# Feed-forward by seven products on one core: VectorE's low part and weight sums placed between the down jobs, and the last pair rounded tile by tile

### Which function is being tuned?

```python
u = rms_norm(x, P['g_pre_ff'][l])
h = jnp.square(jax.nn.relu(jnp.einsum('bsd,df->bsf', u, P['w_up'][l])))
x = x + rms_norm(jnp.einsum('bsf,fd->bsd', h, P['w_down'][l]), P['g_post_ff'][l])
```

### Which lines change?

Four things are done. First, in the down steps 1 to 6 VectorE's low part of the pair just computed is no longer the last operation of `up`, ahead of the first eviction; it is made after the eviction of job 1. Second, `sum_weights` is cut in two: t1 and t2 after job 0, t3 and t4 after job 2; in down 0 the second part of the token sums moves from job 2 to job 3. Third, the first two jobs of downs 1 to 6 are no longer interleaved. Fourth, for the last pair (down 7) the second hidden tile is squared, rounded and split before the first, each alone, and the first two jobs take their parts in the order pair 12, second tile, first tile; there is one more count of the split semaphore for each layer.

```diff
-SPLITS = FF_PLAIN + PAIRS
+SPLITS = FF_PLAIN + PAIRS + 1
 ...
                         parts = [(hidden_tile(p), 2, FF_PLAIN + p + 1) for p in (2 * d - 2, 2 * d - 1)]
+                    if d == DOWNS - 1:
+                        t = hidden_tile(PAIRS - 1)
+                        parts[1:] = [(t + 1, 1, SPLITS - 1), (t, 1, SPLITS)]
 ...
                     def job(k0, tile, count, c, ps):
+                        first = k0
+                        if d == DOWNS - 1 and k0 >= 2:
+                            k0 = 5 - k0
 ...
-                    early = [(block(b0 + e), slot()) for e in range(2)]
+                    early = range(2) if d in (0, DOWNS - 1) else range(0)
+                    blocks = [(block(b0 + e), slot()) for e in early]
                     k0 = 0
                     for tile, count, splits in parts:
                         pe.wait_ge(h_split, l * SPLITS + splits)
-                        for c, ps in early:
+                        for c, ps in blocks:
                             job(k0, tile, count, c, ps)
                         k0 += count
-                    for e in range(2, KT):
+                    for e in range(len(early), KT):
 ...
# ScalarE
                     for i in range(1, len(PRODUCTS)):
                         product_used(i)
+                        if p == PAIRS - 1 and i == 5:
+                            round_hidden(FF_PLAIN + p, H_HL[0][:, hidden_tile(p) + 1], TMP[:, 1])
 
                 def down(d):
                     if d == DOWNS - 1:
-                        round_pair(PAIRS - 1)
+                        round_hidden(SPLITS - 1, H_HL[0][:, hidden_tile(PAIRS - 1)], TMP[:, 0])
 ...
# VectorE
-                def sum_weights(p):
+                def sum_weights_1(p):
 ...
+                    v.tensor_tensor(W_SUM["t1"], b12, b11, ALU.subtract).then_inc(w_summed, 1)
+                    dve.drain()
+                    v.tensor_tensor(W_SUM["t2"], b22, W_SUM["t1"], ALU.subtract).then_inc(w_summed, 1)
+
+                def sum_weights_2(p):
+
+                    b11, b21, b12, b22 = pair_blocks(p)
+                    v.tensor_tensor(W_SUM["t3"], b22, b12, ALU.subtract).then_inc(w_summed, 1)
+                    dve.drain()
+                    v.tensor_tensor(W_SUM["t4"], b21, W_SUM["t2"], ALU.subtract).then_inc(w_summed, 1)
 ...
                 def up(p):
-                    if FF_STEPS[FF_STEPS.index(("up", p)) + 1] == ("up", p + 1):
-                        sum_weights(p + 1)
+                    before_down = FF_STEPS[FF_STEPS.index(("up", p)) + 1][0] == "down"
+                    if not before_down:
+                        sum_weights_1(p + 1)
+                        sum_weights_2(p + 1)
 ...
                     v.scalar_tensor_tensor(out=TMP[:, 1], in0=TMP[:, 1], scalar=0.0, in1=rstd[:, :],
                                            op0=ALU.max, op1=ALU.mult)
+                    if p == PAIRS - 1:
+                        dve.drain()
+                        v.tensor_tensor(TMP[:, 1], TMP[:, 1], TMP[:, 1], ALU.mult).then_inc(h_squared, 1)
                     products(p, 7)
 ...
-                    v.tensor_tensor(TMP, TMP, TMP, ALU.mult).then_inc(h_squared, 1)
-                    low_hidden(FF_PLAIN + p, hidden_tile(p), 2, TMP)
+                    t = hidden_tile(p)
+                    if p == PAIRS - 1:
+                        v.tensor_tensor(TMP[:, 0], TMP[:, 0], TMP[:, 0], ALU.mult).then_inc(h_squared, 1)
+                        low_hidden(FF_PLAIN + p, t + 1, 1, TMP[:, 1:2])
+                        low_hidden(FF_PLAIN + p + 1, t, 1, TMP[:, 0:1])
+                    else:
+                        v.tensor_tensor(TMP, TMP, TMP, ALU.mult).then_inc(h_squared, 1)
+                        if not before_down:
+                            low_hidden(FF_PLAIN + p, t, 2, TMP)
 
                 def down(d):
-                    following = FF_STEPS[FF_STEPS.index(("down", d)) + 1:][:1]
+                    following = [p for kind, p in FF_STEPS[FF_STEPS.index(("down", d)) + 1:][:1]]
                     for e in range(KT):
 ...
-                        if e == 0 and following:
-                            sum_weights(following[0][1])
+                        if e == 0:
+                            for p in following:
+                                sum_weights_1(p)
+                        if e == 2:
+                            for p in following:
+                                sum_weights_2(p)
+                        if e == 1 and 0 < d < DOWNS - 1:
+                            low_hidden(FF_PLAIN + 2 * d, hidden_tile(2 * d), 2, TMP)
                         if d == 0:
                             if e == 1:
                                 sum_tokens_1()
-                            if e == 2:
+                            if e == 3:
                                 sum_tokens_2()
```

More of the change, by code:

```diff
@@ L839, in job @@
                                                    x[:, tile + k, so:so + nn],
-                                                   start=(k0 + k == 0 and w is w_hi and x is H_HL[0]),
-                                                   stop=(k0 + k == 3 and w is w_lo))
-                        if k0 + count == 4:
+                                                   start=(first + k == 0 and w is w_hi and x is H_HL[0]),
+                                                   stop=(first + k == 3 and w is w_lo))
+                        if first + count == 4:
                             mm.then_inc(job_done, 1)
@@ L1886, in sum_weights @@
                         dve.wait_ge(lo_done, (l if p else l - 1) * PIECES + U_PLAIN + last)
-                    one, two = RAWS_FF[r % RAW_FF], RAWS_FF[(r + 1) % RAW_FF]
-                    b11, b21, b12, b22 = one[:, 0:BLOCK], one[:, BLOCK:D], two[:, 0:BLOCK], two[:, BLOCK:D]
+                    b11, b21, b12, b22 = pair_blocks(p)
                     v.tensor_tensor(W_SUM["t1"], b12, b11, ALU.subtract).then_inc(w_summed, 1)
@@ L1894, in sum_weights, with pair_blocks @@
                     v.tensor_tensor(W_SUM["t4"], b21, W_SUM["t2"], ALU.subtract).then_inc(w_summed, 1)
+                def pair_blocks(p):
+                    r = FF_RAW["up", p]
+                    one, two = RAWS_FF[r % RAW_FF], RAWS_FF[(r + 1) % RAW_FF]
+                    return one[:, 0:BLOCK], one[:, BLOCK:D], two[:, 0:BLOCK], two[:, BLOCK:D]
                 def sum_tokens_1():
```

### What does the profiler show before the change?

The page is one execution under the profiler, slowest core; times in us unless marked ns, Lnnn a source line. Parts: engine busy times, 40 slices in busy tenths (PEclk is TensorE's granted clock), DMA queues, the critical chain, the costliest instruction groups (busy, mean ns, idle before and its releaser), DMA issues.

```text
span 2733.7 us, 42881 instructions
## 1 busy us (share of the span) xinstructions
PE 2502.0 (92%) x17468; PEld 2381.3 (87%) x17468; DVE 1613.7 (59%) x2507; ACT 918.5 (34%) x1700; POOL 1004.0 (37%) x532
## 2 busy tenths in 40 slices
PE   7899999999989889998888999999999888999896
PEld 7789889989978789998887898899899778899896
DVE  5771564464565785566577615635646657756656
ACT  4442112344333432333244421223432434333321
POOL 3114223222423275666321232242134223756651
PEclk9999999999989899999999999999999898999998
DMA  3103112223222222222221121132232222222222
GB/s 135 49 24 104 55 49 92 71 87 98 78 66 89 90 85 70 78 83 88 81 69 41 58 85 47 49 103 76 76 101 78 74 74 97 78 78 84 87 70 77
DMA packets 67266, 209.96 MB, mean 77 GB/s; under 512 B 8113, under 2 KB 16177, under 8 KB 67073
## 3 DMA queue, kind: packets, MB, share of 16 engines
q10 hardware_dynamic: 46656, 169.89, 18.9%
q1 hardware_dynamic: 20416, 37.34, 3.9%
HBM read 191.45 MB, written 15.75 MB: 76 GB/s over the span
## 4 chain that ended last, share of the span: by engine, by line
PE 75%; DVE 14%; DVEq 5%; ACT 2%; issue 2%; DMA 2%; POOL 0%; SPq 0%; ACTq 0%
PE job L466 36%; PE job L838 13%; PE job L792 6%; PE aside L529 4%; PE scores L509 3%; PE scores L792 3%; PE job L480 3%; PE scores L393 2%; PE aside L519 1%; DVE rstd L1388 1%; DVEq L1890 1%; DMA raw<-in_w 1%; DVE tmp L1943 1%; PE job L490 1%; DVE tmp L1935 1%
## 5 line engine op out<-in xcount | busy, mean ns | idle before, releaser
L466 PE MATMUL job<-arena,w_hi 128*128 128x288 f32 (+1 forms) x5600 | 1033.3, 305 | 12.2 <-DVE q L1655 5.3
L877 POOL TENSOR_TENSOR w_lo<-raw,w_hi 128x1024 fp32r<-128x1024 f32 x204 | 505.3, 2477 | 1382.5 <-ACT w_hi L904 1382.5
L466 PEld LDWEIGHTS job<-arena,w_hi 128*128 128x128 f32 x5600 | 833.9, 190 | 48.6 <-issue 24.7
L466 PE MATMUL job<-arena,w_lo 128*128 128x288 f32 (+1 forms) x2800 | 610.8, 296 | 0.0
L466 PEld LDWEIGHTS job<-arena,w_lo 128*128 128x128 f32 x2800 | 456.8, 189 | 0.0
L838 PE MATMUL job<-arena,w_hi 128*128 128x288 f32 x2048 | 385.7, 314 | 62.7 <-DVE m L1953 42.6
L838 PEld LDWEIGHTS job<-arena,w_hi 128*128 128x128 f32 x2048 | 328.4, 205 | 67.4 <-issue 58.6
L904 ACT ACTIVATE w_hi<-raw 128x1024 fp32r<-128x1024 f32 x204 | 215.0, 1054 | 436.1 <-PE job L466 244.1
L838 PE MATMUL job<-arena,w_lo 128*128 128x288 f32 x1024 | 232.8, 311 | 0.0
L883 POOL TENSOR_TENSOR w_lo<-w_sums,w_hi 128x512 fp32r<-128x512 f32 x112 | 175.7, 1575 | 154.7 <-ACT w_hi L918 154.0
L883 POOL TENSOR_TENSOR w_lo<-prob,w_hi 128x512 fp32r<-128x512 f32 x106 | 159.5, 1516 | 85.8 <-ACT w_hi L918 85.8
(11 more groups left out here) (224 smaller groups left out, 3831.0 us busy)
## 6 DMA issues: line engine op xcount, KB each, us to landing
raw<-in_w ACTq DMA_DIRECT2D x264, 512.0 KB, 3.5
prob<-in_w ACTq DMA_DIRECT2D x60, 512.0 KB, 3.5
x_spill<-x SPq DMA_DIRECT2D x8, 576.0 KB, 2.8
x<-x_spill SPq DMA_DIRECT2D x8, 576.0 KB, 5.8
bias<-in_bias SPq DMA_DIRECT2D x16, 256.0 KB, 2.7
x<-in_x SPq DMA_DIRECT2D x4, 576.0 KB, 8.4
cs<-in_rope SPq DMA_DIRECT2D x4, 576.0 KB, 3.4
out_o_bandk<-k SPq DMA_DIRECT2D x8, 288.0 KB, 3.2
```

What stands on the lines that cost most here:

```text
L466: mm = pe.matmul(ps[0:m, po:po + nn], w[:, c:c + m], x[:, k, so:so + nn], start=(k == 0 and w is w_hi and x is hl[0]), stop=(k == kt - 1 a ...
L877: nc.gpsimd.tensor_tensor(w_lo[:, c:c + D], RAWS[u % RAW], w_hi[:, c:c + D].bitcast(F32), ALU.subtract).then_inc(lo_done, 1)
```

### How fast was the old version?

| | before |
|---|---|
| median of 3 runs | 2732.77 us (2727.58 to 2733.83) |
| time of the profiled execution | 2735.54 us |
| its span | 2733.7 us |
| TensorE matmul busy | 2502.0 us (92%) |
| VectorE busy | 1613.7 us (59%) |
| ScalarE busy | 918.5 us (34%) |
| GpSimd busy | 1004.0 us (37%) |
| mean granted TensorE clock | 0.959 of full speed |
| share of the chain that ended last | TensorE 75%, VectorE 14% |
| matmuls of the down jobs (line 838), busy and idle before them | 385.7 us (high weights) + 232.8 us (low weights); 62.7 us idle before the first kind |

### What was expected?

TensorE sets the feed-forward's end except at down-step starts, where it waits for VectorE. Waits 42.6 plus slow clock 31 give 74 us; plus 6 and 3, less about 7, net 76: 2657 us, range 2643 to 2692.

### What happened to the run time?

The kernel now needs 2.4% less time.

| | before | after |
|---|---|---|
| median | 2730.18 us (4 runs, 2727.03 to 2733.83) | 2663.44 us (4 runs, 2660.56 to 2667.75) |
| ratio | | 0.9756, 95% interval 0.9735 to 0.9778 |
| profiled execution, span | 2733.7 us | 2666.0 us |
| TensorE matmul busy | 2502.0 us | 2474.4 us |
| mean granted TensorE clock | 0.959 | 0.974 |

What follows compares the result with a forecast made beforehand.

Steps and rivals of the forecast that it cites:

- Its mechanism: Start of down steps: TensorE idles because eviction 0 waits behind the low part; 12 waits cost 42.6 us, plus slow clock afterwards.
- rival of the wait that only moves: Down steps: lengthened low part and sums only move the wait to jobs 3 and 4; time stays 2735 us; within 0.2%: 0.03.
- tight but fit: Down steps: low part and sum halves, 2 to 2.4 us each, fit separate 3.2 us jobs with a 0.76 us eviction.
- The clock term: Behind each of 12 down-step waits, TensorE at half clock loses 2.6 us more, 31 us in all.
- 7 us of small waits: Deduction for small waits that remain, 0.5 us in each of 12 down steps, and some shift of GpSimd's work.
- The last down steps: Last down steps wait 7.4 us for the low part; faster first evictions take back 6 us.
- Down 0: Down 0 waits 4.1 us for an eviction behind the sums; 3 us of it go.

### Why was the prediction right, and which of its terms were off?

The forecast was 76 us of gain to 2657 us; measured were 66.7 us, at 2663.44 us, inside the range. Its mechanism held in the main; one term of the sum was too large, two smaller ones missed in opposite directions, and a cost in another stage was not in it.

**The main cause.** A down step is eight jobs of TensorE of 3.2 us each, and two slots serve them, so VectorE must add a finished job's result into `m` (evict it) before the next job but one can start. Between two evictions VectorE may therefore work about as long as one job takes. Before, the low part (its wait for the rounding and itself, 3.6 us in down 1 of the first layer) stood ahead of eviction 0, and the four weight sums (3.9 us in the mean) ahead of eviction 1. The change puts every piece between two evictions of its own. TensorE's waits for evictions fell from 42.6 to 1.5 us, and the 12 down steps concerned from 375.2 to 312.4 us (means of two traces), 62.8 of the 66.7 us.

**It takes both moves.** The forecast named the low part as what holds up eviction 0, which the trace shows, and took the sums to fit beside it once halved. With the low part moved alone the kernel took 2725.02 us (before: 2729.86) and TensorE still waited 40.6 us, now for eviction 1 behind the whole sums, which took 6.1 us in down 1 since GpSimd was busy there; this is the forecast's rival of the wait that only moves, for this half of the change. With the sums divided alone it took 2725.33 us with 40.5 us of waits, all still for eviction 0. That is 5 us each, and 65 us with both and the last pair as before. Moving the low part alone hands the wait on to the whole sums; dividing the sums alone saves nothing, because they lay in the shadow of the wait for eviction 0. The forecast's claim that the low part and the halves of the sums, each in its own job time, are tight but fit was right: the steps took 26.0 us, where the shortest of them took 25.6 us for its 192 matmuls.

One part of the change was never run alone: that the first two jobs of these steps are no longer interleaved. The interleaved job 0 ends after 36 matmuls of 0.133 us, 4.8 us into the step by that estimate, and in down 1 before the change the square that eviction 0 must follow ended 5.7 us into it, so the order of the jobs did not hold eviction 0 up. What else it does, as to when ScalarE's and GpSimd's work starts, stays open.

**The clock term was too large.** The forecast took 2.6 us for the half clock behind each wait from one down step, which was one of the slower ones. The 12 steps lost (377.4 - 12 x 25.6) / 12 = 5.9 us each in that trace, of which 3.55 us were the wait, so 2.3 us were left; in the second trace of the same kernel the loss was 5.5 us. The forecast gave these steps 67 us after its 7 us of small waits; they gave 62.8. Waits of much the same length cost very different amounts: with the low part moved alone, 12 waits of 2.5 to 3.4 us were followed by no half clock three times, by 3.4 us of it five times and by 6.8 us four times. That the wait causes it is shown: with the wait filled by 26 matmuls that do nothing useful, and the eviction just as late, TensorE ran on at granted clock 1.00 and the kernel was 14.5 us faster than without the filler. This agrees with the Trainium skill, "TensorE: Matmul & The Clock Gate", What's actually happening, which says that a gate sets the clock by how busy the engine has been of late and knows only the two levels: the traces show 1.00 and 0.50 and nothing between.

**The last down steps gave less.** 6 us were forecast for two layers from splitting the last pair tile by tile; the traces show 3.1 us, and with the last pair put back whole the kernel took 2664.88 us, which these runs can't tell from 2663.44. The forecast moved the first eviction forward by the shorter wait. It did not count that behind the wait job 0 now has 18 matmuls to go instead of 12, mostly at half clock. This is the timeline of the kernel after, first layer:

```profile
1296.70 1.23 PE L844 MATMUL job<-arena,w_hi 128*128 128x288 f32 x4 [2.57 <-DVE arena L1871]
```

```profile
1300.93 0.76 DVE L1982 TENSOR_TENSOR m<-job,m 128x576 f32<-128x576 f32 x1 [3.61 <-PE job L844]
```

TensorE resumes after 2.57 us instead of 3.73, yet the first eviction starts 21.3 us after the last up step began, and it was 21.5 us before. In the three other cases of two layers and two traces it is 21.0, 21.8 and 19.8 us, where it was 21.5 each time before; the 19.8 is the one case in which no half clock followed the wait.

**Down 0 and the up steps gave more.** 3 us of the 4.1 us of waits in the two downs 0 were forecast to go. Only 1.6 us of them went (2.5 us are left), but the downs 0 became 5.6 us shorter, with 14.6 us at half clock before and 7.2 us after (means of two traces); half of the difference, an estimate of 3.7 us, makes up the rest. The up steps gave 2.9 us that no term held, all in the third up step of each layer (12.9 us after; 13.8 and 14.9 us in the two traces before).

**What was not foreseen.** The feed-forwards alone gave 74.4 us, close to the 76 of the sum. The step that failed is the silent one, that everything else stays as long as it was: the second layer's mixers, the same code, took 945.8 instead of 938.1 us (means of two traces), with 61.8 instead of 49.8 us at half clock. Half of those 12 us, 6 us, is what matmuls would lose in them, by that estimate most of the 7.7. That the total came as near as it did is in part luck, since the misses have both signs.

### What carries over to other kernels?

Where a few slots tie two engines together, add up the work that the evicting engine does between every two evictions, and compare each such sum with one job of the other engine; work over it must be divided and spread, and moving one of two such blocks only hands the wait to the other. Price a wait of TensorE with the slow clock behind it, as the mean over all its occurrences and not from one. Take the durations of VectorE's work on two SBUF inputs from a place where GpSimd is as busy as it will be after the move. And where two moves may work only together, run them alone and together: here 5 us each alone, 65 us together.

### What did the runs show of the hardware?

VectorE's sums of weights (128x512, two SBUF inputs) and GpSimd's low parts of weights took turns. Two of the sums took 692 and 684 ns in the mean before, and 1480 and 1614 ns when they were moved to where GpSimd makes low parts. It is not enough that the two overlap; what counts is which began first, as down 1 of the first layer before the change shows:

```profile
1081.56 0.69 DVE L1892 TENSOR_TENSOR w_sums<-prob 128x512 f32<-128x512 f32 x1
1081.60 1.78 POOL L883 TENSOR_TENSOR w_lo<-w_sums,w_hi 128x512 fp32r<-128x512 f32 x1 [3.23 <-ACT w_hi L918]
...
1082.34 1.59 DVE L1894 TENSOR_TENSOR w_sums<-prob,w_sums 128x512 f32<-128x512 f32 x1
```

The sum that began just before GpSimd's operation kept its 0.69 us, and GpSimd's took 1.78 us, where another of the same shape took 1.25 us at 1077.12; the next sum began while GpSimd's ran and ended 0.55 us after it. So it is in all 336 sums of three traces (the kernel before, the kernel after, the low part moved alone): the 144 that began while no operation of GpSimd ran took 675 to 694 ns, though GpSimd began an operation during 76 of them, and the 192 others ended 0.54 to 0.56 us after the operation of GpSimd that they had met.

The eviction, with one input in PSUM, was never stretched, also where GpSimd was busy all through it; this row of the kernel after gives its shortest, median and longest duration in ns:

```profile
L1982 DVE TENSOR_TENSOR m<-job,m x112: 742/754/758, 1018.4 to 2642.6; 128x576 f32<-128x576 f32 x112
```

The Trainium skill, "GPSIMD Engine Reference", 1. Specifications, states that GpSimd shares its SBUF interfaces with VectorE and contends with instructions that have two SBUF inputs; the sums and the eviction both agree with it.

The time at half clock in unchanged code was not constant. In the second layer's mixers it was 46 to 52 us in four traces (the kernel before twice, the low part moved alone, the sums divided alone; the stage took 935.6 to 938.8 us) and 62 to 65 us in four others (the kernel after twice, the same with the last pair whole, and the kernel with the wait filled by matmuls; 942.8 to 947.6 us). These two groups differ in how steadily TensorE ran in the feed-forward ahead: the filled kernel and the one with the sums divided alone have VectorE's work in the same order, and TensorE reached the stage only 4.0 us apart, and still it took 944.9 us in the one and 935.6 us in the other. The Trainium skill, "TensorE: Matmul & The Clock Gate", What's actually happening, says that the gate's count runs free of a kernel's start. By that rule such a difference would be chance. Eight traces that fall four and four speak against mere chance and do not exclude it. Why the clock falls more often there stays open.
